# Second feed-forward block: TensorE waits for all four weight units of the input blocks 2, 4, 6 and 8 ahead of each block's first product

## The chip, the cores and the metric

The kernel runs as one program on the 8 cores of one Trainium2 chip. Each core has its own TensorE (PE, matrix products; PEld is its loading of stationary operands), VectorE (DVE), ScalarE (ACT), GpSimd (POOL) and SyncE (SP, which issues the loads), and all cores read their weights from the chip's memory. The cores do not wait for each other. The metric is the device time of the slowest core in microseconds (us), lower being better.

## The reference, cut to what matters

```python
for layer in range(DEPTH):              # DEPTH = 2
    if layer < N_A:
        mix = hgrn2_mixer(h, ...)       # gated linear recurrence
    else:
        mix = swa_sink_mixer(h, ...)    # sliding-window attention with sinks
    h = layer_norm(ALPHA * h + mix, ...)
    h = layer_norm(ALPHA * h + swiglu(h, w_ffn_in[layer], w_ffn_out[layer]), ...)
...
def swiglu(x, w_in, w_out):
    gate, up = jnp.split(x @ w_in, 2, axis=-1)
    return (jax.nn.silu(gate) * up) @ w_out
```

D_MODEL is 1024, the hidden width D_FF is 2816, and everything is float32. The change lies in the `swiglu` of the second layer (`layer == 1` in the kernel), the last large piece of work: behind it come one layer norm and the store. There each core has 128 rows of its own to compute.

## The kernel before

**Weights and their split.** A float32 product is made from three products in a rounded format: each weight tile is split into a high part WH (ScalarE, `split_hi`, L553) and the remainder WL (VectorE, `split_lo`, L562), and the same is done with the activations (XH, XL; HH, HL for the hidden rows). All weights come as units of 128 x 1024 numbers (512 KB) in the fixed order of `BLOCKS`. SyncE issues their loads in that order into 19 landing buffers (`raw...`, L527), ScalarE and VectorE split them in that order into a ring of 11 places, and a TensorE instruction that needs unit n waits for the count of finished splits to reach n (`wait_split`, L488). In this stage every remainder is made by VectorE.

**One step.** The hidden width is cut into 11 groups j = 0 to 10. Input block j (`product`, L575) multiplies the 128 rows by the four units of group j into `bank[j % 2]`. For each unit in turn TensorE waits for its split (L584) and issues six products of 128 x 512: L591, L592 and L593, twice. Behind the second unit stands `middle` (L1589), which calls `turn(j - 1)`: two transposes (L1556) of the hidden rows of the group before. Behind the fourth unit comes the output block j - 1 (`out`, L1560): it waits for both its units and for the split hidden rows, and issues 12 products (L1581 to L1583) into the accumulators. A step is thus 24 + 12 products and two transposes, and the last step ends with one more output block.

**The other engines in a step.** Their order is written out by hand in `ffn_scalar` and `ffn_vector`. From the fourth step on ScalarE does: the high part of the turned hidden rows (`hidden`, L1644, waits for the transposes), the high parts of three units (point `turn`), the silu of the input block just finished (`silu`, L1652), the high parts of three more units (point `in`). VectorE follows in the same order: the low part of the hidden rows (L1712), three remainders, gate times up (`product_of`, L1720), three remainders. The three ahead of L1720 are the first, second and third unit of the next input block; the three behind it are that block's fourth unit and the two units of the output block. In the first steps the order is a little different: of input block 2 the first unit's remainder is made ahead of L1720, and the second, third and fourth behind it.

Of the kernel before, what the change touches and what calls it, by code (L numbers as in the profile page):

```python
# [61 lines left out]
WARM_W = 256  # L62
START_WARM = 14
NORM_WARM = [8, 2, 1]

RAW = 5
RAW_EXTRA = 1
# [123 lines left out]
BLOCKS = product_blocks()  # L191
# [18 lines left out]
UNIT_NO = {u: n for n, u in enumerate(UNITS)}  # L210
# [153 lines left out]
def trunk(nc, A, out):  # L364
    ctx = ExitStack()
    with ctx:
# [119 lines left out]
        def wait_split(engine, n):  # L486

            engine.wait_ge(lo_done_pool if LO_POOL[n] else lo_done, LO_COUNT[n])  # L488
# [86 lines left out]
        def product(pe, name, xh, xl, rows, to, first=True, last=True, between=None):  # L575

            units = dict(BLOCKS)[name]
            for i, (w, x) in enumerate(units):  # L580
                if x is not None and i == 0:
                    wait_split(pe, UNIT_NO[x])

                wait_split(pe, UNIT_NO[w])  # L584
                n = PLACE[w]
                for k in range(2):
                    wh, wl = WH[n][:, 512 * k:512 * (k + 1)], WL[n][:, 512 * k:512 * (k + 1)]
                    sh, sl = xh[:, 2 * i + k, 0:rows], xl[:, 2 * i + k, 0:rows]
                    one = first and i == 0 and k == 0
                    end = last and i == len(units) - 1 and k == 1  # L590
                    nc.tensor.matmul(to, sh, wh, start=one, stop=False)  # L591
                    nc.tensor.matmul(to, sh, wl, start=False, stop=False)  # L592
                    m = nc.tensor.matmul(to, sl, wh, start=False, stop=end)  # L593
                m.then_inc(gemm, 1)
                if between and i + 1 in between:
                    between[i + 1]()
# [148 lines left out]
        def keep_clock(rows, cols, to, n):  # L745

            for _ in range(n):
                nc.tensor.matmul(to[:, 0:WARM_W], rows, cols, start=True, stop=True)
# [673 lines left out]
        def norm_tensor(pe, i, t, banks, parts=(0, 1)):  # L1422
            n = ROWS[t]
            for f in parts:
                pe.wait_ge(n_y[t], 2 * i + f + 1)
                for k in range(4):
                    m = nc.tensor.transpose(bank[banks[f]][:, k * P:k * P + n],
                                            R[t][0:n, (4 * f + k) * P:(4 * f + k + 1) * P], ident[0:n, 0:n])
                m.then_inc(n_tr[t], 1)
# [116 lines left out]
        def ffn_tensor(pe, layer, norm):  # L1546
            steps = STEPS[layer]

            def turn(s):

                n = ROWS[steps[s][1]]
                pe.wait_ge(f_hid[layer], s + 1)
                if s >= 2:
                    pe.wait_ge(f_hlo[layer], s - 1)
                for k in range(2):
                    m = nc.tensor.transpose(bank[2 + s % 2][:, k * P:k * P + n], HB[s % 2][0:n, k * P:(k + 1) * P],  # L1556
                                            ident[0:n, 0:n])
                m.then_inc(f_htr[layer], 1)

            def out(s, between=None, wide=None):  # L1560
                j, t = wide or steps[s]
                n = ROWS[t]
                if wide:
                    pe.wait_ge(w_hl, 2 * (j - 1))
                    hh, hl = (x[j % RING_H][:, :, OWN * t:OWN * t + n] for x in (HWH, HWL))
                else:
                    pe.wait_ge(f_hlo[layer], s + 1)
                    hh, hl = HH[s % 2], HL[s % 2]
                units = [("out", layer, j, k) for k in range(2)]
                order = [(k, f) for k in range(2) for f in range(2)]  # L1570
                if j == FG - 1:

                    order = [(k, f) for f in range(2) for k in range(2)]
                for w in units:
                    wait_split(pe, UNIT_NO[w])
                for i, (k, f) in enumerate(order):
                    at = PLACE[units[k]]
                    sh, sl = hh[:, k, 0:n], hl[:, k, 0:n]
                    to = bank[ACC[t][f]][0:n, :]
                    wh, wl = WH[at][:, 512 * f:512 * (f + 1)], WL[at][:, 512 * f:512 * (f + 1)]  # L1580
                    nc.tensor.matmul(to, sh, wh, start=j == 0 and k == 0, stop=False)  # L1581
                    nc.tensor.matmul(to, sh, wl, start=False, stop=False)  # L1582
                    m = nc.tensor.matmul(to, sl, wh, start=False, stop=j == FG - 1 and k == 1)  # L1583
                    if i % 2 == 1:
                        m.then_inc(gemm, 1)
                    if between and i == 1:
                        between()

            def middle(s):  # L1589
                if s > 0:  # L1590
                    turn(s - 1)
                if steps[s][0] == 0:

                    pe.wait_ge(n_lo[steps[s][1]], 2 * norm + 2)

            for s, (j, t) in enumerate(steps):
                n = ROWS[t]
                if s == 0 and layer == 1:
                    norm_tensor(pe, norm, 0, ACC[0], [0])
                    keep_clock(ident, const[:, 0:WARM_W], bank[2], NORM_WARM[1])  # L1600
                    norm_tensor(pe, norm, 0, ACC[0], [1])
                    keep_clock(ident, const[:, 0:WARM_W], bank[2], NORM_WARM[2])
                if j == 0:
                    pe.wait_ge(n_lo[t], 2 * norm + 1)
                if s >= 2:

                    pe.wait_ge(f_hid[layer], s - 1)
                product(pe, ("in", layer, j, t), XH[t], XL[t], n, bank[s % 2][0:n, :], between={2: lambda: middle(s)})
                if layer == 0 and s == 1:

                    norm_tensor(pe, norm, 1, ACC[1])
                if s > 0:

                    early = layer == 1 and s == len(steps) - 1
                    out(s - 1, (lambda: turn(s)) if early else None)
            last = len(steps) - 1
            if layer == 1:
                out(last)
                return
            for j in WIDE:  # L1620
                if j == 2:

                    wide_in(pe, j, [lambda: pe.wait_ge(f_hid[0], last), lambda: (turn(last), pe.wait_ge(f_hlo[0], last)),
                                    lambda: pe.wait_ge(f_hid[0], last + 1), lambda: pe.wait_ge(f_hlo[0], last + 1)])
                    out(last)
                    continue
                wide_in(pe, j)
                for jo, to in OUTS_AFTER[j]:
                    turned = None
                    if (jo, to) == (FG - 1, 1):  # L1630
                        norm_tensor(pe, 1, 0, ACC[0], [0])
                        turned = lambda: norm_tensor(pe, 1, 0, ACC[0], [1])
                    out(None, turned, wide=(jo, to))
# [184 lines left out]
        def attn_tensor(pe):  # L1818
# [130 lines left out]

            keep_clock(ident, const[:, 0:WARM_W], bank[2], NORM_WARM[0])  # L1950

# [269 lines left out]
        @block.tensor  # L2221
        def _(pe):
            mixer_tensor(pe)
            out_a_tensor(pe)
            ffn_tensor(pe, 0, 0)
            attn_tensor(pe)
            ffn_tensor(pe, 1, 2)
# [106 lines left out]
```

## Time and profile before

| | us |
|---|---|
| median of 3 runs | 682.39 (682.09 to 682.46) |
| the profiled execution | 679.32 |
| its span on the slowest core (core 3) | 677.7 |
| spans of the 8 cores | 667.7 to 677.7 |
| TensorE busy on core 3 | 663.0 |

The span runs from the first to the last instruction of a core; the profiled execution's own time is 1.6 us longer. The stage of the change starts about 564 us into core 3's span. In the page's strips one digit is a fortieth of the span in tenths; PEclk is the TensorE clock that was granted, as a share of full speed.

### The profile page before, as it was taken

Reading aid. Unit: us, or ns where it says so; the run is one execution under the profiler, and the core shown is the slowest. Engines: PE = TensorE matmul, PEld = TensorE weight load, DVE = VectorE, ACT = ScalarE, POOL = GpSimd, SP = SyncE. Lnnn points to the kernel's source line nnn. Section 1 sums busy time; section 2 is a strip of 40 time slices with the busy share of each in tenths; the row PEclk is TensorE's granted clock in tenths of the full one; section 3 lists DMA queues with packets and bytes.
Section 4 is the critical chain, followed back from the end, with each engine's and each line's share of the span. In section 5 each row is a group of like instructions: output and inputs, shape, how many; then the busy total and the mean of one; then the engine's idle time right before and its main releaser. Section 6 shows DMA issues by size and latency. Waiting matters only on the chain.

```text
span 677.7 us, 10974 instructions; the slowest of 8 cores (667.7 to 677.7 us)
## 1 busy us (share of the span) xinstructions
PE 663.0 (98%) x3464; PEld 552.8 (82%) x3464; DVE 463.3 (68%) x635; ACT 358.9 (53%) x522; POOL 121.5 (18%) x91
## 2 busy tenths in 40 slices
PE   8999999999999999999999999999999999999995
PEld 6898878888988888887777988899978778888884
DVE  4643577772933658767974777777676769887785
ACT  4742475545441666646523555554345685576661
POOL 0205520000452500003404000000008540000000
PEclk9999999999999999999999999999999999888887
DMA  8972499934631512248656997787723969999960
GB/s 239 263 200 93 142 176 104 205 98 125 197 115 52 178 50 63 94 156 267 211 194 189 271 290 223 226 254 211 215 90 106 285 232 230 346 332 319 344 228 32
DMA packets 35735, 129.54 MB, mean 191 GB/s; under 512 B 4080, under 2 KB 4288, under 8 KB 35680
## 3 DMA queue, kind: packets, MB, share of 16 engines
q1 hardware_dynamic: 32256, 116.73, 55.3%
q0 software_dynamic: 3008, 11.62, 9.3%
q10 hardware_dynamic: 416, 0.50, 0.3%
q8 instruction: 30, 0.49, 0.3%
q14 instruction: 25, 0.20, 0.1%
HBM read 124.50 MB, written 4.33 MB: 190 GB/s over the span
## 4 chain that ended last, share of the span: by engine, by line
PE 89%; DVE 4%; DMA 3%; issue 2%; ACT 1%; POOL 0%; DVEq 0%; SPq 0%; ACTq 0%; POOLq 0%
PE bank L591 15%; PE bank L593 15%; PE bank L592 15%; PE bank L1478 9%; PE bank L1581 5%; PE bank L1582 5%; PE bank L1583 5%; PE bank L1479 4%; PE bank L728 4%; PE bank L729 2%; PE bank L671 2%; PE bank L824 2%; DMA raw<-in_weights 1%; DMA side_raw<-in_weights 1%; DVE WL L562 1%
## 5 line engine op out<-in xcount | busy, mean ns | idle before, releaser
L562 DVE TENSOR_TENSOR WL<-raw,WH 128x1024 fp32r<-128x1024 f32 x134 | 163.9, 1272 | 47.9 <-ACT WH L553 47.8
L553 ACT ACTIVATE WH<-raw 128x1024 fp32r<-128x1024 f32 x146 | 145.8, 1050 | 16.8 <-DMA raw<-in_weights 14.0
L591 PE MATMUL bank<-WH,XRH 128*128 128x512 f32 x224 | 90.0, 402 | 0.0
L592 PE MATMUL bank<-WL,XRH 128*128 128x512 f32 x224 | 88.8, 396 | 0.0
L593 PE MATMUL bank<-WH,XRL 128*128 128x512 f32 x224 | 88.7, 396 | 0.0
L1478 PE MATMUL bank<-XB,WH 128*128 128x416 f32 x288 | 87.3, 368 | 0.0
L591 PE MATMUL bank<-WH,XB 128*128 128x512 f32 (+1 forms) x200 | 83.8, 419 | 1.2 <-DVE WL L562 0.9
L593 PE MATMUL bank<-WH,XB 128*128 128x512 f32 (+1 forms) x200 | 81.8, 409 | 0.0
L592 PE MATMUL bank<-WL,XB 128*128 128x512 f32 (+1 forms) x200 | 81.7, 409 | 0.0
L562 DVE TENSOR_TENSOR XRL<-raw,XRH 128x1024 fp32r<-128x1024 f32 x28 | 39.3, 1408 | 60.8 <-ACT XRH L553 60.8
L1479 PE MATMUL bank<-XB,WL 128*128 128x208 f32 x288 | 74.3, 258 | 0.0
L1479 PEld LDWEIGHTS bank<-XB,WL 128*128 128x128 f32 x288 | 55.0, 191 | 0.4
L1478 PEld LDWEIGHTS bank<-XB,WH 128*128 128x128 f32 x288 | 54.1, 188 | 1.2
L1581 PE MATMUL bank<-WH,HWH 128*128 128x512 f32 (+1 forms) x132 | 54.4, 412 | 0.0
L1582 PE MATMUL bank<-WL,HWH 128*128 128x512 f32 (+1 forms) x132 | 53.8, 407 | 0.0
L1583 PE MATMUL bank<-WH,HWL 128*128 128x512 f32 (+1 forms) x132 | 53.7, 407 | 0.0
L1419 POOL TENSOR_TENSOR stat<-stat,minus_half 128x1 f32<-128x1 f32 (+1 forms) x6 | 6.0, 994 | 261.1 <-DVE stat L1394 261.1
L593 PEld LDWEIGHTS bank<-WH,XRL 128*128 128x128 f32 x224 | 42.2, 188 | 10.2
L592 PEld LDWEIGHTS bank<-WL,XRH 128*128 128x128 f32 x224 | 42.2, 189 | 9.5
L591 PEld LDWEIGHTS bank<-WH,XRH 128*128 128x128 f32 x224 | 42.2, 189 | 9.4
L591 PEld LDWEIGHTS bank<-WH,XB 128*128 128x128 f32 (+1 forms) x200 | 38.1, 190 | 12.6 <-issue 3.3
L593 PEld LDWEIGHTS bank<-WH,XB 128*128 128x128 f32 (+1 forms) x200 | 38.0, 190 | 10.7
(239 smaller groups left out, 1218.2 us busy)
## 6 DMA issues: line engine op xcount, KB each, us to landing
raw<-in_weights SPq DMA_DIRECT2D x146, 512.0 KB, 6.4
raw<-in_hist SPq DMA_DIRECT2D x28, 512.0 KB, 5.5
raw_late<-in_weights SPq DMA_DIRECT2D x18, 512.0 KB, 17.8
bias_raw<-in_weights SPq DMA_DIRECT2D x12, 512.0 KB, 19.1
bias_scratch<-AO POOLq DMA_DIRECT2D x1, 3712.0 KB, 41.3
out_raw<-in_weights SPq DMA_DIRECT2D x6, 512.0 KB, 18.3
R<-in_weights SPq DMA_DIRECT2D x5, 512.0 KB, 18.9
side_raw<-in_weights SPq DMA_DIRECT2D x5, 512.0 KB, 19.1
```

The lines of the kernel that those rows point to most:

```text
L553: nc.scalar.activation(hi, raw_of(u), ACT.Copy).then_inc(hi_done, 1)
L562: nc.vector.tensor_tensor(lo, raw_of(u), hi.bitcast(F32), ALU.subtract)\
L591: nc.tensor.matmul(to, sh, wh, start=one, stop=False)
L592: nc.tensor.matmul(to, sh, wl, start=False, stop=False)
L593: m = nc.tensor.matmul(to, sl, wh, start=False, stop=end)
L671: m = nc.tensor.matmul(bank[2][:, cols], FH[:, c, cols], VH[k % 2][:, cols], start=k == 0 and a == 0, stop=k == HIST - 1 and a == GROUP - ...
L728: nc.tensor.matmul(to[:, 0:2 * BOTH], WH[at][:, cols], XB[:, k, :], start=k == 0, stop=False)
L1478: nc.tensor.matmul(bank[m][:, 0:2 * BOTH], WH[at][:, cols], XB[:, k, :], start=k == 0, stop=False)
L1479: return nc.tensor.matmul(bank[m][:, 0:BOTH], WL[at][:, cols], XB[:, k, 0:BOTH], start=False, stop=k == KT - 1)
L1581: nc.tensor.matmul(to, sh, wh, start=j == 0 and k == 0, stop=False)
L1582: nc.tensor.matmul(to, sh, wl, start=False, stop=False)
L1583: m = nc.tensor.matmul(to, sl, wh, start=False, stop=j == FG - 1 and k == 1)
```

## The change

Ahead of the first product of the input blocks 2, 4, 6 and 8 of layer 1, TensorE waits for the splits of all four units of the block. The waits per unit inside `product` remain; nothing else is changed.

```diff
 NORM_WARM = [8, 2, 1]
+
+
+WHOLE = [2, 4, 6, 8]
...
                 if s >= 2:
 
                     pe.wait_ge(f_hid[layer], s - 1)
+                if layer == 1 and j in WHOLE:
+
+                    for w, _ in dict(BLOCKS)[("in", layer, j, t)]:
+                        wait_split(pe, UNIT_NO[w])
                 product(pe, ("in", layer, j, t), XH[t], XL[t], n, bank[s % 2][0:n, :], between={2: lambda: middle(s)})
```

## Rows read from the trace of the kernel before

**Rows 1.** The page: busy time by engine, and the span in 40 slices.
```profile
PE 663.0 (98%) x3464; PEld 552.8 (82%) x3464; DVE 463.3 (68%) x635; ACT 358.9 (53%) x522; POOL 121.5 (18%) x91
...
PEclk9999999999999999999999999999999999888887
DMA  8972499934631512248656997787723969999960
```

**Rows 2.** All cores: span, mean granted clock.
```profile
core 0: 672.0 us, clock 0.995
...
core 3: 677.7 us, clock 0.968
```

**Rows 3.** Stretches of 10 us (PE, PEld, DVE, ACT, POOL busy; clock; DMA): core 0, core 3.
```profile
630.00:640.00 10.00, 8.55 (x39) 6.63 (x38) 7.40 (x8) 6.59 (x8) 0.00 (x0) 1.00 1.00 312
...
650.00:660.00 10.00, 10.00 (x40) 8.26 (x40) 7.66 (x8) 6.38 (x8) 0.00 (x0) 0.81 0.39 160
```

**Rows 4.** First and last matmul of two lines in the stage: core 0, then core 3.
```profile
L591 PE MATMUL bank<-WH,XB x88: 387/393/483, 566.8 to 656.4; 128*128 128x512 f32 x88
...
L1583 PE MATMUL bank<-WH,HWL x44: 387/393/400, 578.6 to 664.3; 128*128 128x512 f32 x44
...
L591 PE MATMUL bank<-WH,XB x88: 387/433/532, 564.0 to 662.7; 128*128 128x512 f32 x88
...
L1583 PE MATMUL bank<-WH,HWL x44: 432/433/435, 576.5 to 669.9; 128*128 128x512 f32 x44
```

**Rows 5.** Core 3 in order of time (start, us): from one transpose to input block 8.
```profile
630.91 0.43 PE L1556 MATMUL bank<-const,HB 128*128 128x128 f32 x2
...
631.98 0.42 DVE L1712 TENSOR_TENSOR HWL<-bank,HWH 128x256 fp32r<-128x256 f32 x1 [1.53 <-ACT HWH L1644]
632.93 2.36 DVE L562 TENSOR_TENSOR WL<-raw,WH 128x1024 fp32r<-128x1024 f32 x2 [0.52 <-ACT WH L553]
635.21 1.22 DVE L562 TENSOR_TENSOR WL<-out_raw,WH 128x1024 fp32r<-128x1024 f32 x1
636.34 0.42 DVE L1720 TENSOR_TENSOR HB<-bank,G 128x256 f32<-128x256 f32 x1
636.67 1.22 DVE L562 TENSOR_TENSOR WL<-out_raw,WH 128x1024 fp32r<-128x1024 f32 x1
...
637.47 0.43 PE L591 MATMUL bank<-WH,XB 128*128 128x512 f32 x1
```

**Rows 6.** Core 3: the split and first product at input blocks 2 and 6.
```profile
578.76 3.49 DVE L562 TENSOR_TENSOR WL<-raw_late,WH 128x1024 fp32r<-128x1024 f32 x3
...
579.17 0.43 PE L591 MATMUL bank<-WH,XB 128*128 128x512 f32 x1
...
617.55 3.49 DVE L562 TENSOR_TENSOR WL<-raw,WH 128x1024 fp32r<-128x1024 f32 x3
...
618.04 0.43 PE L591 MATMUL bank<-WH,XB 128*128 128x512 f32 x1
```

**Rows 7.** Core 2 at input block 2.
```profile
577.15 3.49 DVE L562 TENSOR_TENSOR WL<-raw_late,WH 128x1024 fp32r<-128x1024 f32 x3
...
578.07 0.43 PE L591 MATMUL bank<-WH,XB 128*128 128x512 f32 x1
```

**Rows 8.** Restarts of TensorE after a wait: core 3 early, core 0 late.
```profile
13.51 2.47 DVE L562 TENSOR_TENSOR WL<-raw,WH 128x1024 fp32r<-128x1024 f32 x2 [1.32 <-ACT WH L553]
...
14.89 0.47 PE L591 MATMUL bank<-WH,XB 128*128 128x512 f32 x1 [0.92 <-DVE WL L562]
...
638.89 0.42 DVE L1712 TENSOR_TENSOR HWL<-bank,HWH 128x256 fp32r<-128x256 f32 x1
...
639.67 0.47 PE L1581 MATMUL bank<-WH,HWH 128*128 128x512 f32 x1 [1.45 <-DVE HWL L1712]
```

**Rows 9.** Core 0 at input block 4.
```profile
597.92 1.22 DVE L562 TENSOR_TENSOR WL<-bias_raw,WH 128x1024 fp32r<-128x1024 f32 x1
...
598.00 0.40 PE L591 MATMUL bank<-WH,XB 128*128 128x512 f32 x1
```

## The prediction

> **What bounds the kernel now.** I read the page first, then the list of cores, then the last stage by stretches on the slowest core and on a faster one, and last the instructions around the four blocks in order of time. The page shows TensorE busy for 98% of the span, and in the last six slices a granted clock that falls from 1.00 (the level of 2.4 GHz) to 0.8, between the chip's two levels, while the transfers run at nine tenths or more up to two slices before the end [rows 1]. So two things could bound the last stage, TensorE or the weights' arrival. The list of cores tells them apart: core 3, the slowest, has a mean clock of 0.968, core 0 has 0.995 and is 5.7 us shorter [rows 2]. In the stretch from 650 to 660 us core 3's TensorE is busy for all 10.00 us at 0.81, and its transfers are over (share 0.39). Core 0, at full clock, is busy for only 8.55 us of the stretch from 630 to 640 with transfers at 1.00 [rows 3]: a core at full clock catches up with its weights, a core at 0.81 does not. From the first L591 of the stage to the last L1583 core 3 takes 669.9 - 564.0 = 105.9 us and core 0 takes 664.3 - 566.8 = 97.5 us [rows 4]. The stage is bound by TensorE on the cores that end last, so whatever idle time is put into their TensorE is added to the end, and there is none to be regained.
>
> **Why every block is exposed.** The question is when a block's fourth unit is split, against when TensorE now begins the block. Block 8 on core 3 shows it [rows 5]. The two transposes start at 630.91. Out of them follow the high part on ScalarE, the low part L1712 on VectorE at 631.98, three remainders from 632.93, gate times up at 636.34, and the block's fourth unit at 636.67, done at 636.67 + 1.22 = 637.89. TensorE issues its first product of block 8 at 637.47. The fourth unit is thus ready 0.42 us after the block has begun; now it isn't missed, since TensorE needs it only behind 18 products and two transposes. VectorE stood idle for 1.53 us ahead of L1712, for ScalarE, which itself had to wait for the transposes: the chain is started by TensorE's own transposes half a step earlier (637.47 - 630.91 = 6.56 us) and needs 637.89 - 630.91 = 6.98 us. It cannot run ahead. A pause ahead of a block moves that block's transposes, and with them the following chain, by the same time, so the lateness comes back at the next waited block and isn't paid off by the pause before.
>
> **The change part by part.** It removes nothing and moves no instruction of another engine. It adds 16 waits (four blocks of four), of which the last in each block matters; the others, and the four waits in the product behind it, are then met. Behind the waiting instruction stands everything of TensorE: the block's 24 products, the transposes of the hidden rows before and the output block; behind the transposes stand ScalarE's L1644 and VectorE's L1712 with the six splits of the step. No load is issued later for lack of a landing buffer in a way that matters: core 3's loads are done before 660 us [rows 3], so transfers have a slack of some us to the end.
>
> The price of a wait is the lateness of the fourth unit plus the restart. Lateness on core 3:
> - block 2: the second of three remainders that take 3.49 us from 578.76. They end (3.49 - 1.22) / 2 = 1.135 us apart, so it is done at 578.76 + 1.22 + 1.13 = 581.11; the block begins at 579.17; late by 1.94 us [rows 6]. On core 2 the same pair is 577.15 + 2.35 = 579.50 against 578.07, late by 1.43 us [rows 7].
> - block 4: as block 8 within 0.01 us, so 0.42 us [rows 5].
> - block 6: the first of three from 617.55, done at 618.77, against 618.04: 0.73 us [rows 6].
> - block 8: 0.42 us [rows 5].
>
> Sum 3.51 us on core 3, and 3.00 us with core 2's block 2 (its other blocks are alike).
>
> The restart: no wait of TensorE for a weight occurs in this stage on core 3, so I bound it. The nearest wait of this kind is at the start of the kernel: the first of two remainders from 13.51, which take 2.47 together, ends at 14.74, and L591 starts at 14.89, 0.15 us later [rows 8]. The first product behind a wait also shows 0.47 us where the median is 0.39 [rows 4, 8], 0.08 us more: 0.23 us in all. The other end is core 0's wait for L1712: done at 638.89 + 0.42 = 639.31, product at 639.67, 0.36 us [rows 8]; with the same 0.08 it is 0.44 us. The lower end is nothing, if the sequencer had been as far ahead as it is without a wait. I take 0.23 us, since the row is of the same form (L591 for L562), four times: 0.9 us (0 to 1.8).
>
> So core 3 pays 3.51 + 0.92 = 4.4 us, and core 2 pays 3.9 us. On the profiled execution's own time that is 679.32 + 4.4 = 683.7 us.
>
> **From the profiled execution to the median.** The median of the runs is 682.39, 3.1 us above the profiled time. One reading fits: core 0 begins the stage 2.8 us later than core 3 [rows 4], and if it ran it at core 3's pace it would take 8.4 us more: 672.0 + 8.4 = 680.4 us of span, 682.0 us with the 1.6 us that lie around a span, 0.4 us below the median. In the profiled execution core 0 keeps a clock of 1.00. The Trainium skill ("TensorE: Matmul & The Clock Gate", Part 1) says that a limiter of peak current takes a whole die to 13/16 of the clock as long as the load of dense products lasts. The 0.81 of core 3 agrees, but core 0 of the same die keeps 1.00, against the rule; by the rule core 0 would be the last, and by the rows it is core 3. I take the price at 0.81 for the last core in either case, and the middle of the two, 4.15 us: 682.39 + 4.15 = 686.5 us.
>
> **The rivals.**
> 1. Only the first wait costs. If ScalarE and VectorE used the pause at block 2 to get ahead for good, the later waits would be met: 1.66 to 2.17 us, 684.1 to 684.6 us. Against it stands the 1.53 us of idle VectorE, ended by the transposes [rows 5]: the engines have time already and can't use it.
> 2. The price at full clock. On core 0 block 4's fourth unit is done at 597.92 + 1.22 = 599.14 against 598.00, late by 1.14 us [rows 9], since TensorE is faster and the chain isn't. Four times 1.14 + 0.23 is 5.5 us. Where the last core still runs part of the stage at full clock, or where its weights land late at more blocks (as core 3's block 2 against core 2's), the sum is 5.5 us or more: 687.9, and with 1.94 + 0.23 four times 8.7 us, 691.1 us. A core that stays at full clock throughout is no danger: core 0 would end at most at 672.0 + 5.5 = 677.5, below core 3's 677.7 + 4.4 = 682.1.
> 3. The other side, faster: the clock comes back. The four pauses take load off TensorE, of cores at full clock most of all (5.5 us in some 70). If that ends the 0.81, the last core gains up to 8.4 us [rows 4] less the waits at full clock, 5.5, and gains back up to the 1.45 us that it now waits near its end [rows 8]: 682.39 - 8.4 + 5.5 - 1.45 = 678.0 us. It decides from the point where the full clock is back for half of the stage (4.2 of 8.4 us). Against it: core 3's clock is still 0.81 at 650 to 660 [rows 3], and the first pause comes only at 579, when the lower clock is already there (block 2 on core 3 has products of 0.43 us [rows 6], as against 0.39). By the skill's page the limiter follows current, which speaks for some effect; no row shows it let go before TensorE stops. A weaker form: core 0 keeps its 1.00 in the timed runs too, and core 3 is the last: 677.7 + 4.4 + 1.6 = 683.7 us.
> 4. The change does nothing: the four units are there already. The rows of blocks 2, 6 and 8 say no, by 0.42 us or more; it could hold only if the last core of the timed runs is later than its splits in a way no traced core is. 682.4 us.
>
> **How the numbers follow.** The forecast, 685.4 to 687.7 us (3.0 us without any restart, and 4.4 + 0.9 with the longer one), has 64%. Rival 1 has 6%, rival 2 has 8%, rival 3 has 11% in its full form or a half of it (678.0 to 681.9) and 5% in the weaker form, rival 4 has 6%. The predicted time is 686.5 us. The range reaches down to 682.3, which takes in rivals 1 and 4 and the weaker rival 3, and up to 688.8, which takes in the lower half of rival 2; 15% is left out, more than half of it the full rival 3, whose own times are kept apart from the rest. A measurement of this kernel can tell about 0.2%, 1.4 us. Faster by over 0.2%: 11%. Within 0.2%: 8% (rival 4 and the edge of the weaker rival 3, which ends 1.3 us above the median). Slower by over 0.2%: 81%.
>
> **What would show it.** In the profile of the changed kernel TensorE has four idle gaps on the cores at 0.81, ahead of the first L591 of blocks 2, 4, 6 and 8, ended by L562, of about 2.2 (1.7 where the splits are as on core 2), 0.65, 0.95 and 0.65 us, and none elsewhere in the stage; the stage takes 105.9 + 4.4 = 110.3 us from the first L591 to the last L1583. On the cores at full clock the gaps are 1.4 us or more, and the waits near the end shrink. VectorE's idle ahead of L1712 stays at 1.5 us in the odd steps. I am wrong if the gaps after block 2 are missing (rival 1), if the list of cores shows clocks back near 1.00 for cores that had 0.97 (rival 3), or if the gaps at a clock of 0.81 are above 1 us each in blocks 4 to 8 (rival 2).

## The result and the profile after

The change makes the kernel slower. The median is 686.06 us (685.46 to 686.92, 4 runs) against 682.42 us; the ratio is 1.0063, with a 95% interval of 1.0051 to 1.0076, or 4.3 us (3.5 to 5.2). In some executions of any kernel the cores of one die run slower at a lower clock, and such executions (here one of before, at 754.08 us) are left out of every ratio. The profiled execution took 685.46 us with a span of 683.9 us on core 5, where before had 677.7 us on core 3. Of the 6.2 us between the two spans the pauses make up 4.3; core 5 also begins the stage 1.9 us later (565.9 against 564.0 us).

First the page of after (core 5), the lines that answer to [rows 1].

```profile
PE 664.3 (97%) x3464; PEld 552.3 (81%) x3464; DVE 466.2 (68%) x635; ACT 358.6 (52%) x522; POOL 118.0 (17%) x91
...
PEclk9999999999999999999999999999999999888887
DMA  8962599833731612368657986787614969999940
```

Then the list of cores, as [rows 2].

```profile
core 0: 680.6 us, clock 0.968
core 1: 683.0 us, clock 0.968
core 2: 672.0 us, clock 0.998
core 3: 676.8 us, clock 0.994
core 4: 680.4 us, clock 0.969
core 5: 683.9 us, clock 0.967
core 6: 679.9 us, clock 0.968
core 7: 682.8 us, clock 0.968
```

The page hardly differs from before: the cost is not to be seen in shares. The cores tell more. Six of them have a mean clock of 0.968 here, and end 8 to 12 us behind core 2, which kept full clock. In the profile of before it was two of eight.

Next, who TensorE waited for from 560 us to the end (engine, line, releaser: us in total, times, longest), first on core 5 at 0.81, then on core 2 at full clock. Before, core 3 had no such line in this stage. Core 2 of the change also waits once for 0.4 us at a transpose (not shown).

```profile
PE bank L594 <- DVE WL L565: 3.3, 4, 1.5
...
PE bank L594 <- DVE WL L565: 5.9, 4, 1.9
```

Four waits on each, all of the block's first product (L594, before L591) for VectorE's remainder (L565, before L562): the four added ones, on core 5 the only waits in the stage. All six cores at 0.81 show the same four pauses to 0.01 us: 1.51, 0.49, 0.81 and 0.49 us. Then block 8 of core 5 in order of time, to be laid beside [rows 5]: the first product of block 7, the transposes, VectorE's chain and the first product of block 8.

```profile
633.22 0.43 PE L594 MATMUL bank<-WH,XB 128*128 128x512 f32 x1
...
636.37 0.43 PE L1559 MATMUL bank<-const,HB 128*128 128x128 f32 x2
...
637.44 0.42 DVE L1719 TENSOR_TENSOR HWL<-bank,HWH 128x256 fp32r<-128x256 f32 x1 [1.53 <-ACT HWH L1651]
638.39 2.36 DVE L565 TENSOR_TENSOR WL<-raw,WH 128x1024 fp32r<-128x1024 f32 x2 [0.52 <-ACT WH L556]
640.67 1.22 DVE L565 TENSOR_TENSOR WL<-out_raw,WH 128x1024 fp32r<-128x1024 f32 x1
641.80 0.42 DVE L1727 TENSOR_TENSOR HB<-bank,G 128x256 f32<-128x256 f32 x1
642.13 1.22 DVE L565 TENSOR_TENSOR WL<-out_raw,WH 128x1024 fp32r<-128x1024 f32 x1
...
642.68 0.43 PE L1586 MATMUL bank<-WH,HWL 128*128 128x512 f32 x1
643.60 0.52 PE L594 MATMUL bank<-WH,XB 128*128 128x512 f32 x1 [0.49 <-DVE WL L565]
```

The fourth unit is done at 642.13 + 1.22 = 643.35, and from the transposes to there it takes 643.35 - 636.37 = 6.98 us, exactly what it took in [rows 5]. The block begins 0.25 us later, at 643.60, 0.92 us after the last product's start where products follow each other every 0.26 us: 0.66 us are lost. The step from block 7 to block 8 takes 643.60 - 633.22 = 10.38 us. Before, on core 3, it took 637.47 - 627.76 = 9.71 us, 9.72 in most steps; its block 7 begins at

```profile
627.76 0.43 PE L591 MATMUL bank<-WH,XB 128*128 128x512 f32 x1
```

VectorE's idle time ahead of its low part is still 1.53 us in this step, and 2.29 us in each step that follows a pause (blocks 4, 6 and 8): the chain starts with TensorE's transposes and didn't get ahead. The idle time that the row of 643.60 shows, 0.49 us, is smaller than the loss since the product before it is drawn 0.43 us long.

The stage as a whole, core 5: first L594 at 565.9, last L1586 at 676.1, so 110.2 us from start to start, against 105.9 us in [rows 4].

```profile
L594 PE MATMUL bank<-WH,XB x88: 387/433/532, 565.9 to 668.9; 128*128 128x512 f32 x88
...
L1586 PE MATMUL bank<-WH,HWL x44: 432/434/435, 578.4 to 676.1; 128*128 128x512 f32 x44
```

The starts of the blocks give the cost of each wait on core 5. The steps into blocks 4, 6 and 8 take 10.39, 10.70 and 10.38 us against 9.72, so 0.67, 0.98 and 0.66. The step into block 2 takes 11.18 us against 9.52 on core 3 before, so 1.66. The step behind each wait is 0.08 us longer. Together 4.3 us, which is the measured difference by the ratio (by the medians it is 3.6 us).

### The profile page after: what moved, and what is told of

The parts are those of the page before. It is cut to its first block, busy times and chain, and to the rows that moved or that the text cites. A ratio compares the mean times of both kernels' runs of the same rounds, so it can differ in the third digit from the quotient of the medians.

```text
span 683.9 us, 10990 instructions; the slowest of 8 cores (672.0 to 683.9 us)
## 1 busy us (share of the span) xinstructions
PE 664.3 (97%) x3464; PEld 552.3 (81%) x3464; DVE 466.2 (68%) x635; ACT 358.6 (52%) x522; POOL 118.0 (17%) x91
## 4 chain that ended last, share of the span: by engine, by line
PE 86%; DVE 5%; issue 3%; DMA 2%; ACT 2%; DVEq 0%; SPq 0%; ACTq 0%
PE bank L594 15%; PE bank L596 15%; PE bank L595 15%; PE bank L1481 9%; PE bank L1584 4%; PE bank L1482 4%; PE bank L1585 4%; PE bank L1586 4%; PE bank L731 4%; DMA raw<-in_weights 2%; DVE WL L565 2%; PE bank L732 2%; PE bank L674 2%; PE bank L827 2%; ACT WH L556 1%
## 5 line engine op out<-in xcount | busy, mean ns | idle before, releaser
L565 DVE TENSOR_TENSOR WL<-raw,WH 128x1024 fp32r<-128x1024 f32 x134 | 166.5, 1289 | 51.5 <-ACT WH L556 51.5
L594 PE MATMUL bank<-WH,XRH 128*128 128x512 f32 x224 | 90.0, 402 | 0.0
L594 PE MATMUL bank<-WH,XB 128*128 128x512 f32 (+1 forms) x200 | 84.1, 421 | 4.3 <-DVE WL L565 4.3
L565 DVE TENSOR_TENSOR XRL<-raw,XRH 128x1024 fp32r<-128x1024 f32 x28 | 39.2, 1408 | 59.7 <-ACT XRH L556 59.7
L1586 PE MATMUL bank<-WH,HWL 128*128 128x512 f32 (+1 forms) x132 | 53.7, 407 | 0.0
L594 PEld LDWEIGHTS bank<-WH,XB 128*128 128x128 f32 (+1 forms) x200 | 38.0, 190 | 17.3 <-issue 8.2
L594 PEld LDWEIGHTS bank<-WH,XRH 128*128 128x128 f32 x224 | 42.2, 188 | 9.6
```

Source lines behind the costliest of these rows:

```text
L565: nc.vector.tensor_tensor(lo, raw_of(u), hi.bitcast(F32), ALU.subtract)\
```

## The experiments

The experiments ran on five chips, and the chips differ in what matters here: on the first three no core had 0.81 in the last stage (the kernel before took 676.9 to 677.6 us there), on the last two most cores had it (681.3 us). Each ratio is to the kernel before on the same chip. The parts of the change (e1 to e3, e5) were thus run at full clock only; at 0.81 they are seen as the four pauses in the trace of the change. From here on the length of a stage runs to the end of its last product, 0.4 us more than the start-to-start count of [rows 4].

**Every part of the change by itself (e0 to e3, one chip, all cores at full clock).** The kernel before once more; the wait at block 2 alone; those at blocks 4, 6 and 8 alone; and the wait for three units instead of four.

```diff
-WHOLE = [2, 4, 6, 8]
+WHOLE = [2]            # e1_first
+WHOLE = [4, 6, 8]      # e2_rest
```

```diff
-                    for w, _ in dict(BLOCKS)[("in", layer, j, t)]:
+                    for w, _ in dict(BLOCKS)[("in", layer, j, t)][:3]:     # e3_three
```

> The kernel before, unchanged, for the clock and span of every core in several executions. My reading of the gap between the profiled time of before (679.3 us) and the median (682.4 us): in the timed executions a core that begins the last stage late, such as core 0, also has 0.81 there. Then executions near 682.4 us show the last core with a mean clock of 0.968, at least six cores at 0.968, and executions near 679.3 us show fewer. Rival (the gap comes from something else than the last stage's clock): executions of 682.4 us show the same two cores at 0.968 as the profile of before, with all spans 3 us longer.

Measured: 0.9993 (0.9978 to 1.0007), 676.5 us, every core at 0.99 or more. This chip could not answer the question; a later one did (below).

> WHOLE is [2]: only input block 2 is waited for. If every wait pays its own lateness and restart: block 2 alone costs 1.7 to 2.2 us, 684.1 to 684.6 us, and the gap ahead of block 2 is 1.7 to 2.2 us. If the first pause is what costs and the others are met (rival 1): the whole 3.6 us of the change, 686.0 us. If the cost comes from the clock of more cores and not from the pauses: no clear relation, up to 686.

Measured: 1.0003 (0.9983 to 1.0023), -1.2 to 1.6 us. The pause is there, and costs nothing at the end that can be told from noise.

> WHOLE is [4, 6, 8]: block 2 isn't waited for. If every wait pays its own: gaps of 0.65 to 0.75, 0.95 to 1.05 and 0.65 to 0.75 us at a clock of 0.81, together 2.2 to 2.5 us, 684.6 to 684.9 us. If the cost of the later waits depended on the pause at block 2 (rival 1 turned round), other than that: below 683 or above 686 us.

Measured: 1.0016 (1.0000 to 1.0032), 1.1 us. All three pauses are there as well.

> The same four blocks, but TensorE waits ahead of each for the first three units only. In the trace of before the third unit is ready 1.05 us ahead of blocks 4 and 8, 0.74 us ahead of block 6 and 0.8 us (core 3) or less late at block 2. If the lateness of the fourth unit is the price: blocks 4, 6 and 8 cost nothing, block 2 up to 1.0 us; 682.4 to 683.4 us. If the waits cost by themselves, as instructions or as a restart: close to the change, 685 to 686 us.

Measured: 1.0009 (0.9988 to 1.003). TensorE's waits for VectorE's remainder (L565) from 560 us on, core 1 of e1_first, core 1 of e2_rest, core 2 of e3_three:

```profile
PE bank L594 <- DVE WL L565: 1.9, 1, 1.9
```

```profile
PE bank L594 <- DVE WL L565: 4.0, 3, 1.5
```

```profile
PE bank L594 <- DVE WL L565: 0.7, 1, 0.7
```

The pauses are independent of each other: 1.9 us with or without the others, and 4.0 us for the three, which together are the 5.9 us of the whole change. Three units instead of four leave only block 2's on core 2, 0.7 us; the step into block 4 takes 8.56 us on that core as it does without any wait (the step into block 6 is 0.2 us longer). So the instruction "wait" costs nothing, and the fourth unit is the one that is late. On five other cores of that profile, whose weights land later, blocks 6 and 8 show waits of up to 2.2 us even for three units. Since rival 1 asked for the later waits to shrink with the first one present, it is out.

What I had not priced rightly is how much of a pause reaches the end at full clock. My expectations were made for 0.81. Here the unchanged kernel waits for late weights in the last steps (stage idle time of 2.7 to 5.8 us by core), and a pause before that only moves this idle time forward. That the weights are late is seen on ScalarE, which makes the high parts: on core 1 of e0_before it waits for transfers 27 times between 600 and 664 us, most of all for

```profile
ACT WH L553 <- DMA raw_late<-in_weights: 4.3, 7, 1.0
```

On core 3 of the first profile, at 0.81, it waits for none. What a pause does to the late steps is seen on core 1: in e1_first the steps into blocks 9 and 10 take 8.55 and 8.54 us, in the unchanged kernel 10.41 and 9.06 us.

**The change at full clock, and the order of VectorE's work (e4, e5, a second chip, full clock).**

> The change as it is, once more. Where the last core runs the last stage at 0.81: four gaps that add up to 4.0 to 4.5 us, as in the run of the change. Where all cores keep full clock, as in the four runs before this one: my sum for a core at full clock is four waits of 2.0, 1.4, 1.7 and 1.4 us less the waits for late weights that core 0 showed near its end (about 1.5 to 2 us), so 4.5 us over before, 681.7 against 677.2 us. Rival (the late weights absorb nearly all of the pauses at full clock, as block 2 alone cost 0.0 and blocks 4, 6 and 8 cost 1.1 us there): 1 us or less over before, 678 us.

```diff
                     split_lo(dve, ("turn", layer, j, t))
+                    split_lo(dve, ("in", layer, j, t), slice(0, 1))
                     product_of(s)
-                    split_lo(dve, ("in", layer, j, t))
+                    split_lo(dve, ("in", layer, j, t), slice(1, None))
```

> The change, and VectorE makes the fourth unit's remainder ahead of gate times up (L1720 of before) instead of behind it, from the fourth step on. If the fourth unit's lateness and the 0.25 us from ready to the first product set the gap: blocks 4, 6 and 8 each wait about 0.34 us less (0.66, 0.98, 0.66 become about 0.3, 0.6, 0.3 us at a clock of 0.81), 1.0 us less than the change over all. If something else sets the gaps (the transfers, or the waits themselves): the gaps stay.

Measured: the change 1.0033 (1.0011 to 1.0054), 2.2 us; with the fourth unit's remainder ahead of gate times up 1.0019 (0.9999 to 1.0038). My sum of 4.5 us for full clock was too high, since it took 1.5 to 2 us of waits for late weights from core 0 of the first profile, and there are more of them. The four steps are as I had worked them out: on core 1 of e4_change those into blocks 2, 4, 6 and 8 are longer by 2.04, 1.39, 1.70 and 1.39 us than on core 2 of e0_before, where no weights are late in these steps: 6.5 us in all. The waits for L565 on core 1 of e4_change and on core 4 of e5_ahead:

```profile
PE bank L594 <- DVE WL L565: 5.9, 4, 1.9
```

```profile
PE bank L594 <- DVE WL L565: 4.9, 4, 1.9
```

One us less, 0.33 us in each of blocks 4, 6 and 8 (1.22, 1.55, 1.23 become 0.89, 1.21, 0.90): what L1727 takes up on VectorE. The lateness of the fourth unit sets the pause, instruction by instruction. In the times themselves the two kernels can't be told apart.

A second thing stands in e4_change that I hadn't named. Stretches of cores 1 and 3 (columns as in [rows 3]):

```profile
584.00:588.00 4.00, 4.00 (x19) 3.25 (x18) 4.00 (x5) 3.41 (x5) 0.00 (x0) 1.00 0.97 295
```

```profile
580.00:584.00 4.00, 2.12 (x10) 1.46 (x9) 3.48 (x4) 1.46 (x2) 0.00 (x0) 1.00 1.12 300
584.00:588.00 4.00, 4.00 (x13) 3.12 (x13) 0.13 (x1) 0.61 (x2) 0.00 (x0) 0.57 0.86 281
588.00:592.00 4.00, 4.00 (x19) 3.26 (x18) 4.00 (x6) 3.35 (x5) 0.00 (x0) 1.00 1.07 313
```

Behind the pause core 3 issues 13 products in 4 us instead of 19 or 20, at a clock of 0.57, mostly the chip's lower level of 1.2 GHz; the step behind the wait takes 10.20 us instead of 8.61. In this profile six of eight cores have one such fall, four behind block 2's pause and two behind block 8's. It costs 1.6 us each time.

**More waits, and pauses filled with work (e6 to e8, a third chip, full clock).**

```diff
-WHOLE = [2, 4, 6, 8]
+WHOLE = list(range(2, FG))     # e6_all
```

```diff
                 if layer == 1 and j in WHOLE:
 
+                    keep_clock(ident, const[:, 0:WARM_W], bank[7], 8 if j == 2 else 5)     # e7_filled
```

```diff
                     early = layer == 1 and s == len(steps) - 1
+                    if layer == 1 and s >= 7:
+                        keep_clock(ident, const[:, 0:WARM_W], bank[7], 3)     # e8_before_filled, without WHOLE
```

> WHOLE is 2 to 10: the five other blocks are waited for too. If every wait pays its own lateness and restart, and none gets ahead for the next: blocks 3, 5, 7, 9 and 10 pause for about 1.8, 1.2, 1.2, 1.2 and 1.2 us at full clock (0.9 and then 0.5 us at 0.81), and blocks 2, 4, 6 and 8 still for 1.9, 1.2, 1.5 and 1.2 us; a stage at full clock takes about 108.5 us without a fall of the clock, against 101.9 with the change: 5 us or more over the change. If a pause lets the splits get ahead: the pauses of neighbours shrink, and the stage stays below 106 us.

Measured: 1.0126 (1.0069 to 1.0182), 686.3 us. Core 0, without a fall of the clock, needs 109.9 us for the stage, and its waits for L565 are

```profile
PE bank L594 <- DVE WL L565: 12.5, 9, 1.9
```

Nine pauses, each of its own size (1.88, 1.71, 1.22, 1.24, 1.55, 1.24, 1.24, 1.24 and 1.23 us). Blocks 2, 4, 6 and 8 pause for as long as when the odd blocks are not waited for. Nothing gets ahead.

> The change, and TensorE issues products of 128 x 256 that nothing reads ahead of each of the four waits: 8 at block 2, 5 at blocks 4, 6 and 8 (0.216 us each at full clock, so 1.7 and 1.1 us, less than the pauses of 1.9 and 1.2 us). If an idle TensorE is what made the clock fall for a while behind the pause (five of eight cores in the last profile of the change, 1.6 us each): no core at full clock shows a step of 10.2 us behind block 2, the stage takes 102 us on all cores, and the slowest core gains about 1.5 us over the change. If the falls come from something else: as many as before.

Measured: 1.0068 (1.0043 to 1.0094), slower than the change on another chip. I had misread a row: the warm-up line shows x16 for 8 products, so that one takes 0.43 us and not 0.216. In e7_filled the eight are drawn 3.62 us long, and the block behind them begins 580.13 - 576.86 = 3.27 us after their start, longer than the pause (core 0 in order of time, 16 records for 8 products):

```profile
576.86 3.62 PE L751 MATMUL bank<-const 128*128 128x256 f32 x16
...
580.13 0.58 PE L594 MATMUL bank<-WH,XB 128*128 128x512 f32 x1
```

Two stretches, columns as before: core 0 of e7_filled behind these products, and core 2 of e6_all, on the same chip, behind its unfilled pause at block 2 (577.3 to 579.2 us):

```profile
580.00:585.00 5.00, 5.00 (x25) 4.10 (x24) 0.96 (x2) 1.45 (x3) 0.00 (x0) 1.00 1.03 323
...
580.00:584.00 4.00, 4.00 (x13) 3.14 (x12) 0.04 (x1) 0.00 (x0) 0.00 (x0) 0.59 0.99 264
```

As a test of the cause it still speaks: with TensorE idle for 0.5 us at most in the whole stage all eight cores stay at 1.00, and their stages take 104.99 to 105.13 us, where the change has 101.9 or, behind a fall, 103.5 and more. On this same chip four of the eight cores of e6_all fell behind block 2's pause, so it isn't the chip that kept the others up. An idle TensorE is what lets the clock fall behind a pause.

> The kernel before, with three such products ahead of each output block from step 7 on (12 in all, 2.6 us at full clock if nothing covers them). At full clock TensorE is idle there for 2.6 to 5.8 us for late weights. If that idle time covers them, and an idle TensorE lets the clock fall (cores 4 and 5 of the unchanged kernel: a step of 12.4 us instead of 10.4): no such step, and the slowest core is 0 to 1.5 us shorter than before. If they are not covered: up to 2.6 us slower, and at a clock of 0.81, where no idle time covers anything, 3.2 us slower.

Measured: 1.0004 (0.9978 to 1.0029). Twelve unread products, 12 x 0.43 = 5.2 us, cost nothing in the time of the slowest core that can be told from noise (-1.5 to 2.0 us), though the spans of the cores are 1.0 us longer on average. Late weights set the end at full clock, and what TensorE does while it waits for them is nearly free. All eight cores stay at 1.00 in the stage. In e0_before two of eight fell without any added wait, behind a wait for late weights, but on another chip, so this profile alone shows little of the falls.

**Fewer fillers (e9, e10, a fourth chip, most cores at 0.81).** The two edits are those of e7 with 4 and 2 instead of 8 and 5, and of e8 with 1 instead of 3.

> The change with fewer unread products ahead of the waits: 4 at block 2 and 2 at blocks 4, 6 and 8. One of them takes TensorE 0.43 us at full clock (x16 in the trace were 8 products; I had taken half), so 1.7 and 0.86 us, now really less than the pauses of 1.9 and 1.2 us. If an idle TensorE makes the clock fall behind a pause: steps stay at 10.6, 9.95, 10.3 and 9.95 us, no step of 10.2 us behind block 2, stage 102 to 102.5 us on every core, and the kernel 0.5 to 1.5 us faster than the change (1.0033 of before): 1.000 to 1.003. If falls have another cause: some cores still show them.

Measured: 1.0079 (1.0061 to 1.0096), 5.4 us. On a core at 0.81 a filler costs 0.52 us, as e10 shows, so that four of them (2.1 us) cost more than the pause at block 2 that they were to fill, and two (1.0 us) more than those at blocks 4 and 8. Core 3 shows no wait in the stage; the steps into and behind blocks 2, 4, 6 and 8 are 2.1, 1.0, 1.1 and 1.0 us longer than two steps of 9.72 us, 5.2 us together, where the change pays 4.3.

> The kernel before with one unread product ahead of each output block from step 7 on: four, 1.7 us, at full clock covered by the 2.6 to 5.8 us that TensorE waits for late weights there. Twelve of them (5.2 us) cost nothing that was measured (1.0004), with the fall of the clock gone on seven of eight cores. If the falls were what made the slowest core slow: 0.5 to 1.5 us faster than before. If the arrival of the weights sets the end whatever TensorE does: no change, 1.000.

Measured: 1.0039 (1.0024 to 1.0055). Both expectations were written for full clock, and six to eight cores had 0.81 here, so that they test something else, and the gain that I had hoped for at full clock wasn't tested. On core 1 of e10_before_short the stretch from 640 to 660 us is

```profile
640.00:660.00 20.00, 20.00 (x80) 16.63 (x79) 14.83 (x16) 12.28 (x17) 0.00 (x0) 0.81 0.85 290
```

TensorE is never idle, each step with a filler takes 10.24 us instead of 9.72, and the four add 2.1 us, where 2.7 us (1.6 to 3.7) were measured. The same kind of filler that costs next to nothing twelve times over at full clock costs its full length at 0.81: this is the difference between a stage bound by weights and one bound by TensorE, on two chips. In e9_short two cores kept full clock, and their stages take 101.9 and 102.1 us without a fall, as expected of them.

This chip also answers the question of e0. In 11 executions the kernel before took 680.2 to 682.9 us, with all eight cores at 0.967 to 0.970 in eight of them and six cores in the other three. The fifth chip shows the other half: there one execution of 678.9 us has two cores near 0.968, as the first profile (679.3 us) had, one of 679.6 us has four, and those of 680.1 us and more have four to eight.

**A pause before the clock falls (e11, a fifth chip).**

```diff
-WHOLE = [2, 4, 6, 8]
+WHOLE = [1]
```

> WHOLE is [1]: one pause, ahead of input block 1, just before the clock of most cores falls to 0.81 where it falls. The fourth unit of block 1 is ready 2.30 us behind the block's first product in the trace of before, so the pause should lengthen the step from 5.6 to 8.2 us. If load in the first steps decides on the 0.81 and a pause there takes enough off: more cores at full clock than in the kernel before, and the time is below before. If not: where the clock falls to 0.81, 2.6 us slower than before with as many cores at 0.968; where all keep full clock, the late weights of the last steps absorb most of the 2.6 us, 0 to 1 us slower.

Measured: 1.0019 (0.9998 to 1.0041). The cores of the profiled execution:

```profile
core 0: 669.2 us, clock 0.995
core 2: 667.5 us, clock 0.998
core 6: 680.4 us, clock 0.967
core 7: 680.9 us, clock 0.966
```

Only cores 6 and 7 have the lower clock. Of all 11 executions of this kernel below 700 us ten had one such pair of cores, (4, 5) or (6, 7), and one had both. Of the 16 of before on this chip one had one pair, six had two, eight had three, and one had all four. The pause comes at 568 to 574 us, around the point at which the clock falls where it falls, and more cores keep theirs. In the profile the two cores that fell to 0.81 did so at 568.5 and 568.7 us, just ahead of their own pauses; in the profiles without this pause the falls come at 569.2 to 573.2 us. It doesn't pay: one pair of cores still falls, pays the 2.6 us of the pause, and sets the time. Over all these executions the mean is 1.8 us longer than that of before, though the spans of its cores are shorter on average. Core 7's stage takes 110.4 us, core 2's 97.8 us. A part of core 7's is a second fall behind its pause: its clock is 0.71 on average from 570 to 580 us, and its step into block 2 takes 11.04 us, against 9.81 us on core 6. Four of the six cores at full clock have a stretch at the lower level behind the pause as well.

## Why the prediction was right, point by point

- **What bounds the kernel** was right: on the cores at 0.81 the stage is TensorE's, without slack, and the added idle time reaches the end in full (4.3 us of pauses, 1.0063 in time; e10_before_short shows the same with another kind of work).
- **Every wait pays, none gets ahead** was right, and is shown by e1, e2 and e6_all: each pause has its size whichever others are present. Those runs had full clock; at 0.81 the trace of the change shows all four pauses, and VectorE's idle time ahead of L1719 is 1.53 us or more from block 4 to block 10.
- **The lateness of the fourth unit** was right to 0.01 us at block 8 (0.42 us predicted; 0.66 us lost, less 0.25 us of restart, is 0.41), and e3_three and e5_ahead show that it is the cause. Of the two values for block 2 the last core had one near core 2's: 1.66 us lost less 0.25 us of restart is 1.41 us late, where I had 1.43 for core 2 and 1.94 for core 3.
- **The restart was sized too small.** I took 0.15 + 0.08 = 0.23 us from the start of the kernel; in this stage it is 0.25 us from the fourth unit to the first product and 0.08 us behind it, 0.33 us: 0.1 us more for each wait, 0.4 us in all. It lies within the two ends (0 and 0.44). The forecast stood between the two values for block 2, 0.25 us above the lower one that came true, so the two misses partly cancel, and that was luck: 4.15 us predicted, 4.3 us in the trace.
- **From the profile to the median.** That the runs of before at 682.4 us have late-starting cores at 0.81 too is supported, not shown for those very runs: on the fourth chip executions of 680.2 to 682.9 us have six or eight cores at 0.968, and on the fifth the one with two such cores is the shortest, 678.9 us. The Trainium skill's rule ("TensorE: Matmul & The Clock Gate", Part 1) that the limiter takes a whole die is not what these traces show: with cores 0 and 1 at 0.968, cores 2 and 3 of the same die had 0.998 and 0.994. It takes cores in pairs: (0, 1), (2, 3), (4, 5), (6, 7).
- **Rival 3**, the clock coming back, did not happen: all six cores kept 0.81 through four pauses to the end of the stage. But its mechanism isn't empty, as e11_one shows: a pause ahead of the fall kept cores out of it. I had put the decision at the pauses behind the fall, where it is no longer open.
- **The price at full clock** was right by steps (1.39 us at block 4 on core 1 of e4_change, where I had 1.37; 6.5 us for all four, where I took 5.5 since I priced each like block 4), but I left out what comes behind them: the clock falls to its lower level behind some pauses, 1.6 us each. It didn't matter for the result, as the two cores at full clock end 7 us or more ahead of the last one, and neither had such a fall in the profile of the change. Nor was a sum of steps the price in time there: late weights absorb two thirds of the 6.5 us (2.2 us measured in e4_change).

## What to carry to other kernels

Waiting for all inputs of a block at once costs the lateness of the last one against the block's start, at every block again, if the work that makes the inputs is started by the block before; ask what starts the producer before you hope that a pause lets it get ahead. Whether such idle time reaches the end depends on the stage's bound, and that can differ from core to core and chip to chip by nothing but the granted clock: read the list of cores, not only the slowest one's page. Where a median lies above a profiled execution, look for a core that starts later and ran at the better clock in the profile.

## What the runs showed of the hardware

The granted clock of 0.81 came or stayed away by chip: in the last stage no core had it on three chips, two to eight cores had it on the other chips, always both cores of a pair. One pause of TensorE ahead of the fall took the number from mostly four or six to two, on one chip. A pause may be followed by a stretch at the lower level (0.57 on average over 4 us, one step 1.6 us longer at full clock): behind pauses of 1.88 us at block 2 it happened to three of eight cores in e1_first, four each in e4_change, e5_ahead and e6_all, and to none when the pauses were filled with products (e7_filled). What decides which core falls stays open; pauses of the same length, 1.88 us at block 2, were followed by a fall on some cores and not on others. Nor was it tried to pause ahead of the fall for longer or on all cores alike, which is the one direction that these runs leave for a faster kernel: a stage at full clock took 97.8 us, against 106.3 us at 0.81.
